# Dividing the 31 taps of a depthwise convolution by channels between VectorE and GpSimd

**Profiler page.** How to read it: one execution, slowest core, us unless ns; L and a number is a source line. 1 busy time by engine, 2 the same in 40 slices (tenths; PEclk the granted TensorE clock), 3 DMA queues, 4 the chain that set the end, 5 groups by cost and what they waited for, 6 DMA issues and landing times.

```text
span 643.0 us, 9314 instructions; the slowest of 8 cores (638.8 to 643.0 us)
## 1 busy us (share of the span) xinstructions
PE 621.7 (97%) x3656; PEld 587.1 (91%) x3656; DVE 303.7 (47%) x528; ACT 275.0 (43%) x452; POOL 225.9 (35%) x166
## 2 busy tenths in 40 slices
PE   6999999999999999999999999999999999997995
PEld 4998798989998999999999999999999999797951
DVE  4935155787665563333333333322222157659514
ACT  5736755454243443333333333323333455632540
POOL 0111417505427445333444444233434425340000
PEclk8999999999999999999999999999999999999898
DMA  8889212221322445444334433453343392499500
GB/s 235 243 241 325 78 34 87 78 66 34 99 70 94 124 130 167 129 130 124 120 123 126 124 122 119 130 152 119 110 142 116 128 309 70 66 288 323 187 1 33
DMA packets 26427, 86.73 MB, mean 135 GB/s; under 512 B 2980, under 2 KB 6632, under 8 KB 26000
## 3 DMA queue, kind: packets, MB, share of 16 engines
q1 hardware_dynamic: 26248, 85.88, 44.0%
q10 hardware_dynamic: 136, 0.26, 0.4%
HBM read 85.35 MB, written 0.79 MB: 134 GB/s over the span
## 4 chain that ended last, share of the span: by engine, by line
PE 86%; DVE 7%; ACT 2%; DMA 1%; issue 1%; SPq 1%; POOL 0%; DVEq 0%; POOLq 0%
PE acc_bank L503 23%; PE acc_bank L504 22%; PE acc_bank L505 22%; PE acc_bank L854 3%; PE acc_bank L686 3%; DVE co L1796 2%; PE acc_bank L950 2%; PE acc_bank L818 2%; PE X L673 1%; PE acc_bank L566 1%; DMA raw<-in_weights 1%; DVE w_lo L415 1%; SPq L442 1%; PE acc_bank L891 1%; DVE xp_lo L1391 1%
## 5 line engine op out<-in xcount | busy, mean ns | idle before, releaser
L503 PE MATMUL acc_bank<-A_hi,w_hi 128*128 128x384 f32 (+1 forms) x536 | 183.2, 342 | 0.2 <-POOL w_lo L415 0.2
L504 PE MATMUL acc_bank<-A_lo,w_hi 128*128 128x384 f32 (+1 forms) x536 | 180.7, 337 | 0.0
L505 PE MATMUL acc_bank<-A_hi,w_lo 128*128 128x384 f32 (+1 forms) x536 | 180.3, 336 | 0.0
L415 POOL TENSOR_TENSOR w_lo<-raw,w_hi 128x1024 fp32r<-128x1024 f32 x53 | 131.1, 2476 | 120.2 <-ACT w_hi L984 120.2
L984 ACT ACTIVATE w_hi<-raw 128x1024 fp32r<-128x1024 f32 x102 | 106.2, 1049 | 61.7 <-PE acc_bank L505 45.0
L415 DVE TENSOR_TENSOR w_lo<-raw,w_hi 128x1024 fp32r<-128x1024 f32 x49 | 68.7, 1403 | 87.3 <-ACT w_hi L984 87.2
L503 PEld LDWEIGHTS acc_bank<-A_hi,w_hi 128*128 128x128 f32 x536 | 100.7, 188 | 2.1 <-POOL w_lo L415 0.9
L504 PEld LDWEIGHTS acc_bank<-A_lo,w_hi 128*128 128x128 f32 x536 | 101.1, 189 | 0.7
L505 PEld LDWEIGHTS acc_bank<-A_hi,w_lo 128*128 128x128 f32 x536 | 100.8, 188 | 0.0
L503 PE MATMUL acc_bank<-hid_hi,w_hi 128*128 128x384 f32 x176 | 59.5, 338 | 0.0
L504 PE MATMUL acc_bank<-hid_lo,w_hi 128*128 128x384 f32 x176 | 59.5, 338 | 0.0
(11 more groups left out here) (335 smaller groups left out, 963.3 us busy)
## 6 DMA issues: line engine op xcount, KB each, us to landing
raw<-in_weights SPq DMA_DIRECT2D x134, 512.0 KB, 4.5
raw<-in_weights SPq DMA_DIRECT2D x8, 384.0 KB, 7.2
x_rows<-in_x_tok SPq DMA_DIRECT2D x2, 1536.0 KB, 16.0
wv<-in_weights SPq DMA_DIRECT2D x4, 512.0 KB, 13.6
h<-in_x_win SPq DMA_DIRECT2D x8, 193.0 KB, 7.3
row_t<-in_rows SPq DMA_DIRECT2D x1, 1540.0 KB, 15.6
bias<-bias_scratch SPq DMA_DIRECT2D x8, 192.0 KB, 7.9
out<-xr SPq DMA_DIRECT2D x2, 256.0 KB, 2.1
```

The costliest lines, as they stand in the source:

```text
L415: eng.tensor_tensor(w_lo[b][:, :], raw_of(name), f(w_hi[b][:, :]), ALU.subtract).then_inc(lo_made[b], 1)
L503: pe.matmul(dst, a_hi, b_hi_, start=start, stop=False)
L504: pe.matmul(dst, a_hi, b_lo_, start=False, stop=False)
L505: return pe.matmul(dst, a_lo, b_hi_, start=False, stop=stop)
```

**Old kernel.**

| what | value |
|---|---|
| time, median of 3 runs | 644.26 us (643.76 to 644.3) |
| time of the profiled execution | 644.76 us |
| its span, slowest core (core 7) | 643.0 us |
| spans of the 8 cores | 638.8 to 643.0 us |
| TensorE matmuls busy | 621.7 us (97%) |
| VectorE busy | 303.7 us (47%) |
| ScalarE busy | 275.0 us (43%) |
| GpSimd busy | 225.9 us (35%) |
| chain that ended last, by engine | PE 86%, DVE 7%, ACT 2% |
| of it the accumulating taps (L1796) | 2% |
| GpSimd's last operation | 568.97 to 575.68 us |

**Computes.**

```python
CONV_WIDTH_2 = 31
CONV_PAD = CONV_WIDTH_2 // 2

def mixer_conformer_conv(a, b, gate, conv_w, conv_b, ln_g, ln_b):
    y = a * jax.nn.sigmoid(b)
    y = lax.conv_general_dilated(
        y, conv_w[:, None, :], window_strides=(1,), padding=[(CONV_PAD, CONV_PAD)],
        dimension_numbers=('NWC', 'WIO', 'NWC'), feature_group_count=W_B) + conv_b
    y = layer_norm(y, ln_g, ln_b)
    return jax.nn.silu(y) * jax.nn.silu(gate)
```

**Patch.** VectorE adds up the taps of the first 128 channels alone. Its running sum lies in the PSUM bank `X[1]`, and the last tap writes the first half of `co`. GpSimd takes the other 128 channels: for each tap one product into a half of the tile `cot`, by turns, and one sum into the second half of `co`. The product of a tap waits for the sum of two taps before, the sum for its product and for the sum before it. GpSimd begins when `yb` is there, after its work on the bias. TensorE's transposes of `co` wait for both engines. VectorE's wait for the late inputs, which stood a few operations earlier as well, is told once more, and bank `ba` is released by the first tap.

```diff
             dst = begin("cot")
             pe.wait_ge(*co_made(1))
+            pe.wait_ge(co_side, TAPS2)
             for j in range(2):
                 mm = pe.transpose(dst[:, j * P:(j + 1) * P], co[:, j, :], ident[:, :])
...
             pool.tensor_tensor(bias[:, :, :], bias[:, :, :], kmask[:, :].unsqueeze(1).broadcast_to([P, HEADS2, W]), ALU.add).then_inc(bias_made, 1)
+            pool.wait_ge(yb_made, 1)
+            for tap in range(TAPS2):
+                src, term = yb[:, 1, tap + 1:tap + 1 + P], cot[:, tap % 2 * P:(tap % 2 + 1) * P]
+                if tap > 1:
+                    pool.wait_ge(co_side, tap - 1)
+                pool.tensor_tensor(term, src, col("conv2", 2 * tap + 1).broadcast_to([P, P]), ALU.mult).then_inc(co_terms, 1)
+                pool.wait_ge(co_terms, tap + 1)
+                if tap:
+                    pool.wait_ge(co_side, tap)
+                pool.tensor_tensor(co[:, 1, :], term, co[:, 1, :] if tap else col("conv2_b", 1).broadcast_to([P, P]), ALU.add).then_inc(co_side, 1)
...
-            release(dve.tensor_tensor(yb[:, :, :], yb[:, :, :], edges[:, :].unsqueeze(1).broadcast_to([P, 2, EW]), ALU.mult), "ba")
+            dve.wait_ge(late_in, 16 * LATE)
+            dve.tensor_tensor(yb[:, :, :], yb[:, :, :], edges[:, :].unsqueeze(1).broadcast_to([P, 2, EW]), ALU.mult).then_inc(yb_made, 1)
+            dve.wait_ge(yb_made, 1)
+            release(dve.tensor_scalar(X[1][:, 0:P], yb[:, 0, 1:1 + P], col("conv2", 0), col("conv2_b", 0), ALU.mult, ALU.add), "ba")
 
             released(dve, "ba")
             taps = []
 
             def convolve(first, last):
                 for tap in range(first, last):
-                    for j in range(2):
-                        src, w = yb[:, j, tap + 1:tap + 1 + P], col("conv2", 2 * tap + j)
-                        if tap == 0:
-                            taps.append(tick(dve.tensor_scalar(co[:, j, :], src, w, col("conv2_b", j), ALU.mult, ALU.add)))
-                            continue
-                        tick.wait(taps[-2])
-                        ins = dve.scalar_tensor_tensor(co[:, j, :], src, w, co[:, j, :], ALU.mult, ALU.add)
-                        if tap == TAPS2 - 1 and j == 1:
-                            ins.then_inc(co_made.sem, 1)
-                        else:
-                            taps.append(tick(ins))
-
-            convolve(0, TAPS2)
+                    src, w = yb[:, 0, tap + 1:tap + 1 + P], col("conv2", 2 * tap)
+                    if taps:
+                        tick.wait(taps[-1])
+                    part = X[1][:, 0:P]
+                    ins = dve.scalar_tensor_tensor(co[:, 0, :] if tap == TAPS2 - 1 else part, src, w, part, ALU.mult, ALU.add)
+                    if tap == TAPS2 - 1:
+                        ins.then_inc(co_made.sem, 1)
+                    else:
+                        taps.append(tick(ins))
+
+            convolve(1, TAPS2)
             dve.wait_ge(bias_made, 1)
             for e in E_ORDER:
                 biased(e)
```

More of the change, by code:

```diff
@@ L308, in build @@
          oT_made, o_gated, cu_made, tap_made, b_hi, sg_ffn, hid_made, hidh_made, hidl_made, p_hi_made, p_lo_made, gate_made, var_made, off_made,
-         bias_made, p_made, y2_made, fin_made, c_made, x2_made, pn_made, warm_made, c_added, gt_scaled, cg_made, kv_fixed) = map(sem, (
+         bias_made, p_made, y2_made, fin_made, c_made, x2_made, pn_made, warm_made, c_added, gt_scaled, cg_made, kv_fixed, yb_made, co_side, co_terms) = map(sem, (
              "vec_in const_in p_in late_in bias_in fvec_out stored acc_done part_used act_tick dve_tick wk_lo "
@@ L313, in build @@
              "o_gated cu_made tap_made b_hi sg_ffn hid_made hidh_made hidl_made p_hi_made p_lo_made gate_made var_made off_made bias_made p_made "
-             "y2_made fin_made c_made x2_made pn_made warm_made c_added gt_scaled cg_made kv_fixed").split())
+             "y2_made fin_made c_made x2_made pn_made warm_made c_added gt_scaled cg_made kv_fixed yb_made co_side co_terms").split())
         a1_hi, a2_hi, a3_hi = stages("operand_hi", 8, 8, 8)
```

**After the run.** Slower: a run takes 0.89% more time than it did.

The changed kernel took 649.95 us, median of 4 runs (649.24 to 650.24), against 644.26 us before: a ratio of 1.0089, with a 95% interval of 1.0069 to 1.0109. It is 0.9% slower, and the interval lies clear of 1. Some executions of either kernel were over 1.5% slower than its fastest, such as one of 720.16 us of the kernel before, and are left out of every comparison here. The profiled execution took 650.24 us, its slowest core is now core 2, with a span of 648.4 us.

What follows compares the result with a forecast made beforehand. VectorE's taps and TensorE's product order set the pace; the 6.3 us won becomes idle time waiting for GpSimd, and a clock fall adds 3.0 us: 647.2 us against 644.26 before, between 643.4 and 650.6, chance of slower 0.71.

Steps and rivals of the forecast that it cites:

- VectorE's part ends near 588.0 us, and TensorE no longer waits for the score banks: VectorE's 31 dependent operations at 0.38 us, about 11.9 us from 576.1; scores emptied before TensorE needs the banks at 589.7.
- TensorE would come to the transposes near 598.6 us: TensorE's arrival at the transposes of the convolved tile, forecast near 598.6 us against 604.87 before.
- the 6.3 us won: TensorE ahead of the transposes: 3.31 us idle and most of 3.0 us lost clock go, then become idle time there.
- A tap costs GpSimd 0.93 us, so it is done at 604.9 us: GpSimd's chain ahead of the transposes: 31 taps at 0.93 us take 28.8 us, ending at the time of before.
- 0.14 was forecast: On GpSimd, an operation waiting for the last result starts about 0.14 us after that one's end.
- 0.36 was forecast: On GpSimd, the next independent 128x128 operation starts 0.36 us after the one before it.
- the 0.03 us added for further waits: GpSimd's tap: 0.54 + 0.36 = 0.90 us, taken as 0.93 for the added waits.
- The rival: GpSimd hides its waits, 0.77 us a tap, done at 600.0; clock holds, time 639.4 us; chance of faster 0.16.
- The clock falls in front of the transposes as it did in front of the earlier group of 32 products, for 3.0 us: TensorE's clock falls after idling at the transposes, as at 593, in front of 64 products: plus 3.0 us.

**Why the prediction was right on the direction, and where its sum was off.**

The main cause: the division moved the end of the convolution to GpSimd, which needs 27.6 us for its 31 taps and is done near 603 us, about when TensorE came to the transposes of the convolved tile in the kernel before (600.7 to 604.9 us on its eight cores, median 603.0). TensorE now arrives near 598.9 us, stands idle for 4.1 to 4.6 us, and goes on at half the clock. Runs put numbers on it. With 9 of GpSimd's 31 taps left out, so that TensorE need not wait, the median span of a core fell from 643.8 to 637.3 us, 4.1 us below the kernel before (641.4): that is what the shorter VectorE part is worth when nothing takes it back. Of the 6.5 us between, 2.3 us are the clock: with four matmuls put into the idle stretch the transposes came at the same time, the clock stayed up and the span fell from 643.95 to 641.65 us. The other 4.2 us, by subtraction, are the wait itself; the idle stretch in the trace is of that length. So -4.1 + 4.2 + 2.3 is the price of the change, +2.4 us a core (643.8 against 641.4 us), and on another chip it was the same (643.95 against 641.5 us). That is 0.4% of the time. The 5.7 us of the first measurement hold more, a low clock of one die, which is told below.

Point by point:

- *VectorE's part ends near 588.0 us, and TensorE no longer waits for the score banks.* Right. 29 dependent taps took 11.32 us, 0.39 us each (forecast 0.38); the last ended at 587.7 us. TensorE's idle time ahead of the group fell from 3.31 to 0.16 us, and the 32 products from 6.51 to 3.84 us.
- *TensorE would come to the transposes near 598.6 us.* Right: 598.9 us on the slowest core. That the 6.3 us won would all turn into idle time was too much: TensorE stood for 4.38 us there.
- *A tap costs GpSimd 0.93 us, so it is done at 604.9 us.* Near, but 1.7 to 2.7 us too late: GpSimd was done at 602.2 to 603.2 us on the eight cores, and the transposes came at 602.4 to 603.4 us. Taps came at 0.89 us: a product of 0.40 us, then about 0.08 us of waiting (0.14 was forecast), then a sum of 0.455 us, and the next product starts 0.41 us after the sum's start (0.36 was forecast). These two errors nearly cancel within a tap; the 0.03 us added for further waits did not show, about 1 us over 31 taps. The chain also began at 574.6 to 575.7 us instead of 576.1. The rival, 0.77 us a tap with every wait hidden, did not come. The Trainium skill's GPSIMD Engine Reference says in section 2.1 that completion gates whatever waits on an instruction's semaphore and does not hold back the next GpSimd instruction; the trace agrees: a product starts before the sum ahead of it has ended (577.30 against 576.89 + 0.45), and a sum only after its product has.
- *The clock falls in front of the transposes as it did in front of the earlier group of 32 products, for 3.0 us.* Right in kind, too large in size. The 64 products took 8.40 to 9.68 us instead of 7.31, and the transposes of the convolved tile and of `vt` behind them took some 0.6 us more on seven of the eight cores; the run that kept the clock up put the whole at 2.3 us.
- *Set off against the wait: a gain of 6.3 us, the idle time and the lost clock ahead of that earlier group.* Here the sum failed. The forecast took the idle time and the lost clock ahead of the earlier group from the slowest core of one trace, 3.31 and 3.0 us, and made the time out of that core alone. Even there the clock cost 2.7 us and not 3.0, as the same 32 products took 6.51 us at the low clock and 3.84 us at the full one. And the eight cores differed. Two of them went through that group in 3.84 us, with no loss of clock, and came to the transposes at 600.7 and 601.3 us; the core it was read from came at 604.9 us, the last. One of the two, core 5, in the trace of the kernel before:

```profile
591.50 3.84 PE L854 MATMUL acc_bank<-x,raw 128*128 128x128 f32 x32 [2.83 <-DVE mx L1761]
...
600.68 0.38 PE L911 MATMUL acc_bank<-ident,co 128*128 128x128 f32 x2
```

  The median core lost 2.9 us to the wait and 1.5 us to the clock there, and the 4.1 us that were won fit that, not 6.3. The price of the change was the difference of whole cores, +2.4 us, and not the +3.0 of that core. That the two lie close is partly luck: the gain and the idle time were both put about 2 us too high, and these errors cancel.
- *647.2 us against 649.95 us measured.* With the +2.4 us a core alone the time would have been 646.7 us, by estimate; the rest was not foreseen. The forecast had no term for the low clock of a whole die. In the profiled execution the slowest core ran at a granted clock of 0.81 from about 613 us on. From the end of the 64 products to the end of the span it needed 34.5 us (613.9 to 648.4), where the slowest core before needed 30.3 us (612.7 to 643.0): 4.2 us. That is the larger part of the 5.7 us that were measured, and the change does not bring it on by itself. In the 14 further executions of the changed kernel that were compared, on two chips, the dies lay within 1.5 us of each other, and the ratio was 1.0030 (1.0006 to 1.0054) and 1.0023 (1.0001 to 1.0045). The kernel before shows something near it: in 7 of its 39 executions there, two neighbouring cores stood at 645.5 to 646.9 us with a mean granted clock of 0.978 to 0.984, much as the four cores of die 0 did here (0.980 to 0.986); no trace shows at what clock these pairs ran, and when. Why all of die 0 was low in each of the four executions of the first measurement, and the kernel before took 643.76 to 644.3 us beside them, is not settled: no later execution showed it again, and nothing here tells the chip of that measurement from its work.

The Trainium skill's TensorE: Matmul & The Clock Gate, Part 1, in its warning on the peak-current limiter, tells of a third state of the clock at 13/16, 81%, that takes a whole die; the trace of the first measurement agrees with the value and with the die (0.81 on the four cores of die 0, on none of die 1).

**What to carry to other kernels.**

Work that is divided between two engines ends with the slower of them: here 30 dependent steps at 0.39 us on VectorE stand against 31 taps at 0.89 us on GpSimd, so an even division by channels leaves VectorE done 15.5 us before GpSimd (587.7 against 603.2). Ask when the consumer will come once its earlier wait is gone: a saving ahead of it turns into idle time in front of the next wait, and on TensorE that idle time is paid a second time through the clock, 2.3 us here. And read a cost of the clock from all cores of a trace: one core's 2.7 us were another's nothing.

**What the runs showed of the hardware.**

- In or behind an idle stretch of 4.1 to 4.6 us the granted clock fell on all eight cores, from 1.00 to 0.50 on core 2, 1.2 of 2.4 GHz; with 3.60 us of it filled by matmuls, and 0.66 us left idle, it stayed at 1.00 there, and the 64 products took 7.31 us on all eight cores.
- Idle stretches of 2.8 to 3.3 us, in the kernel before, were followed by a fall of the clock on six cores (the 32 products took 5.18 to 6.51 us) and by none on two (3.84 us, granted clock 1.00). The length of the wait alone does not tell them apart: 2.82 us stands on both sides.
- A granted clock of 0.81 was held on all four cores of one die from about 613 us to the end of TensorE's work near 641 us, in an execution whose other die was at 0.94 to 1.00. The 16 products of 128x512 took 8.66 us there and 7.10 us on the other die.
- VectorE's tap with its running sum in PSUM took 0.356 us, against 0.341 us in SBUF before. Its pitch rose from 0.26 to 0.39 us: each tap now waits for the last, where the two halves alternated before. No run parts the wait from the place of the sum.
